# Sample attention under the K and V heads, heads computed half by half over three PSUM banks, another order at the gate's end, and 23 instead of 18 extra weight slots

## The edit

The score pages are placed after the units 33 to 46 (u's row blocks and K heads) and the value pages after 53 to 63 (V heads), each with four page buffers, where before both were under va with five and seven. A K or V head no longer has two banks of its own out of two pairs: both units' first half of the columns is computed into one bank, then both units' second half into the next, with banks 2, 3 and 4 in turn. q's first row block comes one head earlier. The weight slots grow from 18 to 23 extra ones, and the first of them open in va. The gpm and x_own loads and the stores of v move from SyncE's queue to GpSimd's. At the gate's end the mixer's first half runs before the last units of va, and each half of the gate is finished by itself.

```diff
--- before.py
+++ after.py
@@ -67,7 +67,7 @@
 PER_F = KF // KU
 PER_KV = KD // GK
-ROW_HEADS = (4, 4, 5, 6)
+ROW_HEADS = (3, 4, 5, 6)
...
@@ -89,13 +89,20 @@
 U_DN = U_UP + N_UP * PER_D
 UNITS = U_DN + NBLK_D * PER_F
-RAW, HI = 6, 4
-EXTRA_KEYS, EXTRA_X, EXTRA_HI = 5, 8, 2
-EXTRA_DONE = 5
-EXTRA = EXTRA_KEYS + EXTRA_X + EXTRA_DONE
-U_EXTRA = U_WO + RAW
-PSLOTS = 5
-VSLOTS = PSLOTS + 2
+RAW, HI, EXTRA_HI = 6, 4, 2
+X_ONE, KEYS, X_ZERO = 5, 4, 8
+AT_X_ONE = U_VA + RAW
+AT_KEYS = AT_X_ONE + X_ONE
+AT_QBLK = AT_KEYS + KEYS + 4
+AT_X_ZERO = U_WO + 13
+AT_V = AT_X_ZERO + X_ZERO
+AT_U = AT_V + 1
+AT_WM = AT_U + 1
+AT_VT = AT_WM + 1
+EXTRA = X_ONE + KEYS + 1 + X_ZERO + 1 + 1 + 1 + 2
+KSLOTS, VSLOTS = 4, 4
 DMA_SCRATCH = 16512
 TPB = BLK // P
...
@@ -291,11 +300,14 @@
     root_one = sb("root_one", [M, 1])
     assert top[1] <= 229344, top
-    slot_of, unit_before = place_units(RAW, U_EXTRA, limit_x + [UNITS] * (EXTRA_KEYS + EXTRA_DONE))
+    slot_of, unit_before = place_units(
+        RAW,
+        [AT_X_ONE] * X_ONE + [AT_KEYS] * KEYS + [AT_QBLK] + [AT_X_ZERO] * X_ZERO + [AT_V, AT_U, AT_WM] + [AT_VT] * 2,
+        [U_WO - 1] * 3 + [U_UP - 1] * 2 + [UNITS] * (KEYS + 1) + limit_x + [UNITS] * 5)
     times_filled = [slot_of[:u + 1].count(slot_of[u]) for u in range(UNITS)]
-    raw_at = [raw_ring + 4 * UNIT * i for i in range(RAW)] + extra_x + extra_keys + [u_at, qblk_at, wm_at] + [
...
     def value_at(n):
-        return min(ET_AT + 2 + n // 3, U_WO - 1)
+        return ET_AT + 2 + 2 * n // 3
     TAIL = U_WO + HI - 1
     HTAIL = U_UP + HI - 2
-    def value_slot(n):
-        return (n + PSLOTS) % VSLOTS
-    def value_fills(n):
-        return n // VSLOTS + 1 + (len(range(value_slot(n), PAGES, PSLOTS)) if value_slot(n) < PSLOTS else 0)
     up_banks = [4, 5, 6, 7]
...
-            if u == U_EXTRA:
+            if u == AT_X_ONE:
+                sp.wait_ge(w_used, U_VA)
+            elif u == AT_KEYS:
+                sp.wait_ge(ps_ready, H)
+                sp.wait_ge(k_stored, 16)
+            elif u == AT_QBLK:
+                sp.wait_ge(pg_used, 2 * PAGES)
+            elif u == AT_X_ZERO:
                 sp.wait_ge(w_used, U_WO)
-                sp.wait_ge(pg_used, 2 * PAGES - VSLOTS)
-            elif u == U_EXTRA + EXTRA_X:
-                sp.wait_ge(kv_stored, 48)
-                sp.wait_ge(sO_ready, 1)
-            elif u == U_EXTRA + EXTRA_X + EXTRA_KEYS - 1:
+            elif u == AT_V:
                 sp.wait_ge(o_ready, 2)
-            elif u == U_EXTRA + EXTRA_X + EXTRA_KEYS:
+                sp.wait_ge(v_stored, 32)
+            elif u == AT_U:
...
-            if n >= PSLOTS:
-                pool.wait_ge(pg_used, n - PSLOTS + 1)
-            page(n, kpages, pg[:, n % PSLOTS, :], pg_landed[n % PSLOTS])
+            if n >= KSLOTS:
+                pool.wait_ge(pg_used, n - KSLOTS + 1)
+            page(n, kpages, pg[:, n % KSLOTS, :], pg_landed[n % KSLOTS])
         def value_page(n):
             if n == 0:
-                pool.wait_ge(wm_ready, H)
-                pool.wait_ge(ps_masked, H)
-                pool.wait_ge(vt_evac, H)
-                pool.wait_ge(vn_evac, 1)
-            elif VSLOTS - PSLOTS <= n < VSLOTS:
-                pool.wait_ge(pg_used, range(value_slot(n), PAGES, PSLOTS)[-1] + 1)
+                pool.wait_ge(qT_ready, 1)
+            elif n == 1:
+                pool.wait_ge(sn_ready, 1)
+            elif n == 2:
+                pool.wait_ge(sT_ready, 1)
             elif n >= VSLOTS:
                 pool.wait_ge(pg_used, PAGES + n - VSLOTS + 1)
-            page(n, vpages, vp[value_slot(n)][:], pg_landed[value_slot(n)])
+            page(n, vpages, vp[n % VSLOTS][:], vp_landed[n % VSLOTS])
         pool.wait_ge(idx_ready, 1)
-        pool.wait_ge(w_used, U_VA)
-        for n in range(PSLOTS):
+        pool.wait_ge(x_sum, 4)
+        for n in range(PAGES):
             key_page(n)
-        for n in range(VSLOTS - PSLOTS):
+        for n in range(PAGES):
             value_page(n)
-        for n in range(PSLOTS, PAGES):
-            key_page(n)
-        for n in range(VSLOTS - PSLOTS, PAGES):
-            value_page(n)
+        pool.wait_ge(vt_evac, H)
+        pl.dma_start(v_out, V[HALO:NQ, 0, :, :]).then_inc(v_stored, 16)
...
+            at(PAGE_AT[4 * g + 3] + 3, s_scores, g)
+        at(U_V + 3, s_exps)
+        at(ET_AT + 2, s_columns)
+        at(U_VA + 8, s_values)
         at(last_of(U_VA, 0) + 2, va_rows, 0)
         at(last_of(U_VA, 0) + 2, va_roots, 0)
         at(U_WO, va_rows, 1)
         at(U_WO, va_roots, 1)
-        at(TAIL, s_values)
-        for i in range(2):
-            at(TAIL, o_norm, i)
-            at(TAIL, o_roots, i)
-        for p in range(4):
-            at(TAIL, mix_high, p)
+        at(TAIL, mix_high, 0)
+        at(TAIL, o_norm, 0)
+        at(TAIL, o_roots, 0)
+        at(TAIL, o_norm, 1)
+        at(TAIL, mix_high, 1)
...
@@ -1166,11 +1161,21 @@
             head = next(n for n in range(2 * H) if kv_at(n) <= u < kv_at(n) + PER_KV)
             i = u - kv_at(head)
-            pe.wait_ge(w_lo, u + 1)
-            if i == 0 and head >= 3:
-                pe.wait_ge(kv_evac, head - 2 if head < 5 else head - 1)
-            kv_half(u, head, i, 0)
-            kv_half(u, head, i, 1).then_inc(w_used, 1)
+            if i == 0:
+                pe.wait_ge(w_lo, u + 1)
+                if head == 3:
+                    pe.wait_ge(kv_evac, 1)
+                elif head > 3:
+                    pe.wait_ge(kv_evac, head - 1)
+                kv_half(u, head, 0, 0)
+                pe.wait_ge(w_lo, u + 2)
+                kv_half(u + 1, head, 1, 0)
+            else:
+                if head > 3:
+                    pe.wait_ge(kv_evac, head)
+                kv_half(u - 1, head, 0, 1).then_inc(w_used, 1)
+                kv_half(u, head, 1, 1).then_inc(w_used, 1)
         def row_sums():
...
@@ -1377,22 +1394,22 @@
             at(score_at(h) + 2, v_turn, h)
         at(VN_AT, v_new_turn)
         for n in range(PAGES):
-            at(page_at(n), s_scores, n)
-        at(LAST_PAGE, s_new)
+            at(PAGE_AT[n], s_scores, n)
+        at(U_V, s_new)
         at(ET_AT, s_turn)
+        for n in range(PAGES):
+            at(value_at(n), s_values, n)
+        at(VN_AT + 3, s_new_values)
+        at(U_WO - 3, mixer, 0)
         end = U_WO - 1
-        for n in range(PAGES):
-            if n == VA_PAGE:
-                at(end, o_prompt, 0)
-            at(value_at(n), s_values, n)
+        at(end, o_prompt, 0)
+        at(end, o_sample, 0)
+        at(end, mix_turn, 0)
         at(end, o_prompt, 1)
-        for i in range(2):
-            at(end, o_sample, i)
-        for j in range(2):
-            at(end, mixer, j)
-        for p in range(3):
-            at(end, mix_turn, p)
-        at(U_WO + 1, mix_turn, 3)
+        at(end, mixer, 1)
+        at(end, o_sample, 1)
+        for p in range(1, 4):
+            at(U_WO + p - 1, mix_turn, p)
         at(U_UP - 1, h_turn)
         for b in range(N_UP):
```

More of the change, by code:

```diff
@@ L109, with place_units @@
 C_ALL = C_BS + H
-def place_units(ring, first, limits):
+def place_units(ring, firsts, limits):
     slots = ring + len(limits)
@@ L118, in place_units @@
     for u in range(UNITS):
-        free = [i for i in range(slots) if i < ring or (u >= first and u <= limits[i - ring])]
+        free = [i for i in range(slots) if i < ring or firsts[i - ring] <= u <= limits[i - ring]]
         i = min(free, key=lambda n: (had[n], n))
@@ L161, in build @@
     a = [x_at + 2 * KD * XH * 4, 0]
-    pg_at = a[0]
-    pg = sb("pg", [P, PSLOTS, H * P], at=a)
+    x_one = [x_at + 2 * KD * XH * 4 + 4 * UNIT * i for i in range(X_ONE)]
+    a[0] += X_ONE * 4 * UNIT
     vaA = sb("vaA", [M, H * HD], at=a)
     vaB = sb("vaB", [PREV, H * HD], at=a)
-    gva_at = a[0]
     gva = sb("gva", [P, H * HD], at=a)
-    O_sb = nc.alloc_sbuf_tensor_at("O_sb", [DT, H * HD], F32, offset=gva_at)
     assert a[1] <= x_end
@@ L175, in build @@
     hl = sb("hl", [P, KD, M], F32R, at=a)
+    assert x_one[2] < a[0] - 2 * KD * M * 4 <= x_one[3]
     h_sb = sb("h_sb", [M, D], at=a)
@@ L185, in build @@
     pair_size = 2 * TPB * M * 4
-    extra_x = [x_at + 4 * UNIT * i for i in range(EXTRA_X)]
-    limit_x = [U_UP + 2 * PER_D * (4 * UNIT * i // pair_size) + PER_D for i in range(EXTRA_X - 1)] + [U_UP]
-    a = [extra_x[-1], 0]
+    x_zero = [x_at + 4 * UNIT * i for i in range(X_ZERO)]
+    limit_x = [U_UP + 2 * PER_D * (4 * UNIT * i // pair_size) + PER_D for i in range(X_ZERO - 1)] + [U_UP]
+    a = [x_zero[-1], 0]
     assert x_at + KF // TPB * pair_size <= a[0]
@@ L191, in build @@
     cvv = [sb(f"cvv{i}", [P, TPB, M], at=a) for i in range(2)]
-    assert max(a[1], extra_x[-1] + 4 * UNIT) <= x0_end
+    assert max(a[1], x_zero[-1] + 4 * UNIT) <= x0_end
     r2_at = top[0]
@@ L197, in build @@
     a = [r2_at, 0]
-    ee = nc.alloc_sbuf_tensor_at("ee", [NQ, 2, SEQ], F32, offset=r2_at)
+    vnew = nc.alloc_sbuf_tensor_at("vnew", [DT, H * HD], F32, offset=r2_at)
```

(163 more changed lines are left out.)

32 lines of the change are left out of this document (10 added, 22 removed).

## The program it belongs to

```python
z = rmsnorm(x, g_pre_mix) @ w_in                    # 2048 -> 5120
u, va, q, k, vb = split(z)                          # 1024 columns each
u = gelu(u); va = rmsnorm(gelu(va), g_v_a)
a_out = u * (tril(w_s) @ va + b_s)                  # chunks of 128 rows
w = softmax(q1 k1 / 8) - lam * softmax(q2 k2 / 8)   # 8 heads, two halves of 64
o = w @ v                                           # samples: keys and values of 16 pages of 128 and the 8 new rows
mix = concat(a_out, (1 - lam_init) * rmsnorm(o, g_subln)) @ w_out
h = x + rmsnorm(mix, g_post_mix)
c = causal_dwconv(hist, rmsnorm(h, g_pre_ffn) @ w_up)   # 2048 -> 2 * 5632
y = h + rmsnorm((gelu(c_gate) * c_val) @ w_down, g_post_ffn)
```

## Where the time went without the edit

| | before |
|---|---|
| median of three runs | 874.3 us (873.35 to 878.03) |
| the profiled execution: its time, its span | 871.08 us, 869.1 us |
| spans of the eight cores | 853.0 to 869.1 us |
| mean granted TensorE clock | 0.962 to 0.976 |
| TensorE, VectorE, ScalarE busy | 786.6, 614.8, 494.9 us |
| DMA | 224.07 MB, mean 258 GB/s |
| first matmul of w_out starts | 389.03 us |

### One profiled run, no edit

One profiled execution on the slowest core, in us unless ns is written; L12 is line 12 of the kernel. 1 busy time (PEld: TensorE's weight loads), 2 busy tenths in 40 slices (PEclk: granted clock), 3 DMA queues, 4 the chain that ended last, 5 costly groups with the idle time before them and its releaser, 6 DMA issues.

```text
span 869.1 us, 11925 instructions; the slowest of 8 cores (853.0 to 869.1 us)
## 1 busy us (share of the span) xinstructions
PE 786.6 (91%) x4622; PEld 550.9 (63%) x4622; DVE 614.8 (71%) x814; ACT 494.9 (57%) x653; POOL 45.4 (5%) x60
## 2 busy tenths in 40 slices
PE   4999999999999479887789999999999999999994
PEld 4985777999998247664455555555555555566552
DVE  5976545264555115164799999999999999987784
ACT  6725455232334016156467787777768767877672
POOL 0300000000002322400000000000000000000000
PEclk9999999999999779998789999999999999999998
DMA  8727567224223976899998999999999999999990
GB/s 256 237 75 248 208 222 242 78 81 100 73 74 125 323 244 242 278 324 296 264 344 299 308 330 336 327 334 329 335 335 325 331 330 339 333 334 332 333 354 35
DMA packets 63717, 224.07 MB, mean 258 GB/s; under 512 B 8813, under 2 KB 9273, under 8 KB 63433
## 3 DMA queue, kind: packets, MB, share of 16 engines
q1 hardware_dynamic: 59021, 206.51, 72.3%
q0 software_dynamic: 4640, 16.81, 5.8%
HBM read 221.86 MB, written 1.43 MB: 257 GB/s over the span
## 4 chain that ended last, share of the span: by engine, by line
PE 49%; DMA 30%; DVE 13%; SPq 3%; ACT 2%; issue 2%; POOL 1%; DVEq 0%; ACTq 0%; POOLq 0%
DMA out_hist<-up_sb 14%; PE pb L1220 9%; PE pb L1221 8%; PE pb L1222 8%; DVE wl L839 7%; DMA wraw<-in_wstream 7%; PE pb L1139 6%; PE pb L1140 6%; PE pb L1141 6%; DMA pg<-in_kpages,idx 4%; DMA gpm<-in_gpm 2%; DMA xr<-in_xall 2%; DVE acc L835 2%; ACT wh L587 1%; DMA vp<-in_vpages,idx 1%
## 5 line engine op out<-in xcount | busy, mean ns | idle before, releaser
L839 DVE TENSOR_TENSOR wl<-wraw,wh 128x1024 fp32r<-128x1024 f32 x376 | 446.5, 1221 | 82.4 <-ACT wh L587 80.7
L587 ACT ACTIVATE wh<-wraw 128x1024 fp32r<-128x1024 f32 x376 | 379.8, 1052 | 120.3 <-PE pb L1141 47.8
L1139 PE MATMUL pb<-xh,wh 128*128 128x260 f32 x512 | 147.7, 288 | 15.2 <-DVE xl L829 11.2
L1220 PE MATMUL pb<-wh,hh 128*76 128x512 f32 x352 | 142.6, 405 | 6.9 <-DVE wl L839 5.2
L1140 PE MATMUL pb<-xl,wh 128*128 128x260 f32 x512 | 145.8, 285 | 0.0
L1141 PE MATMUL pb<-xh,wl 128*128 128x260 f32 x512 | 145.8, 285 | 0.0
L1222 PE MATMUL pb<-wl,hh 128*76 128x512 f32 x352 | 138.9, 395 | 0.0
L1221 PE MATMUL pb<-wh,hl 128*76 128x512 f32 x352 | 138.8, 394 | 0.0
L1139 PEld LDWEIGHTS pb<-xh,wh 128*128 128x128 f32 x512 | 97.4, 190 | 23.3 <-DVE wl L839 16.2
L1140 PEld LDWEIGHTS pb<-xl,wh 128*128 128x128 f32 x512 | 97.5, 191 | 0.0
L1141 PEld LDWEIGHTS pb<-xh,wl 128*128 128x128 f32 x512 | 97.4, 190 | 0.0
(11 more groups left out here) (170 smaller groups left out, 686.8 us busy)
## 6 DMA issues: line engine op xcount, KB each, us to landing
wraw<-in_wstream SPq DMA_DIRECT2D x376, 512.0 KB, 15.6
xr<-in_xall SPq DMA_DIRECT2D x8, 524.0 KB, 12.7
out_hist<-up_sb SPq DMA_DIRECT2D x44, 4.0 KB
gpm<-in_gpm SPq DMA_DIRECT2D x1, 608.0 KB
x_own<-in_xown SPq DMA_DIRECT2D x1, 608.0 KB
gpf<-in_gpf SPq DMA_DIRECT2D x1, 608.0 KB
out_y<-y_sb SPq DMA_DIRECT2D x4, 152.0 KB
gva<-in_gva SPq DMA_DIRECT2D x1, 512.0 KB, 12.3
```

The costliest lines, as they stand in the source:

```text
L587: sc.activation(wh[hi_of[u]][:], wraw[slot_of[u]][:], ACT.Copy).then_inc(w_hi, 1)
L839: v.tensor_tensor(wl[slot_of[u]][:], wraw[slot_of[u]][:], wh[hi_of[u]][:].bitcast(F32), ALU.subtract).then_inc(w_lo, 1)
L1139: mm(out, whi, xhi, start=first, stop=False)
L1220: mm(out, xhi, whi, start=first, stop=False)
```

## Expected

Bounds: TensorE in the heads, TensorE with idle waits and low clocks in sample attention, full DMA engines from w_out on. 874 - 23 (earlier w_out) - 10 (prefetch and gpm wait) = 841 us, range 824 to 860.

## Timing with the edit

Faster: a run takes 3.4% less time than it did.

The changed kernel takes 844.16 us (median; before 874.14 us beside it): a ratio of 0.9663, 95% interval 0.9643 to 0.9683, so 30 us less. The profiled execution has a span of 842.6 us on its slowest core, where before had 869.1.

The account below looks back on a forecast made before the run.

Parts of the forecast that it names:

- Moving the pages under the K and V heads removes 33 us of idle and slow-clock time and gives 10 back: 268 to 392 us: about 22 us idle and 11 us by clock can go; 4 us gate latency, 6 us K's row blocks returned.
- So w_out starts 23 us earlier: Start of w_out: about 23 us earlier, near 366 us instead of 389.
- At w_out's start 13 units are loaded instead of 6, worth 11 us: Start of w_out: about 13 weight units loaded instead of 6, 7 x 1.58 = 11 us of transfers done before.
- The wait for gpm goes: Just after sample attention in va: VectorE's 11.4 us wait for gpm should mostly go.
- Both together bring 10 us more: After w_out's start: loaded units, engine limit and gpm wait together count 10 us more, as gains overlap on the same queue.
- TensorE and VectorE would bound the full part after 6% more speed: Full part: TensorE busy 56.3 and VectorE 55.8 of 60 us, so not more than 6% goes faster before they bound it.
- The way to a slower kernel, pages missing their places and the clock falling to 0.83 under the heads: K and V heads: TensorE stands, 30 us lost against 23 won, prefetch gone, 881 us; slower by over 0.5% given 0.05.

## Looking back

### Why the prediction was right

The forecast was 841 us with 824 to 860; measured were 844.2 us, 30 us less than before. The main cause of the 30 us: from w_out on (weight units 80 to 375) the time is set by the weight transfers (DMA share 0.99 to 1.00 at 331 GB/s; with VectorE's work in w_up cut to 20 of 60 us and a third of TensorE's matmuls left out the kernel took 857.8 us against 857.0), and the change puts the weight queue ahead by 20 us as that part begins (unit 100 issued at 363.6 instead of 383.5 us) and keeps it from stopping in it. It can be ahead because the 16.8 MB of pages, their waits and their buffers are out of the va stage. Five weight slots that this opens there are worth 13.6 us, and the gpm load's new queue 7 to 10 us, each shown by a run with that part alone taken back.

- *Moving the pages under the K and V heads removes 33 us of idle and slow-clock time and gives 10 back.* Right in size for that part: from weight unit 16 to w_out's start 306.6 us became 283.6 us, 23.0 less, and TensorE's idle time and lost clock from 94 us to w_out fell by 26 us on the slowest core. The page matmuls came cheap, 0.54 us a page of scores. TensorE waited for no page, and its clock stayed at 1.00 under the heads.
- *So w_out starts 23 us earlier.* Too much by 7 us: it starts 15.6 us earlier (median of cores; 18 on the slowest). The prediction did not look at the start of the kernel, where q's first row block now comes one head earlier and the norm's sums wait until both units of K head 2 have had their first half. The changed kernel and, below it, the kernel before from 40 to 60 us (us; busy time and instructions of TensorE, its weight loads, VectorE, ScalarE and GpSimd; granted clock; DMA share; GB/s):

```profile
40.00:60.00 20.00, 15.61 (x107) 15.16 (x106) 12.59 (x6) 2.98 (x5) 3.49 (x12) 0.83 0.13 47
```

```profile
40.00:60.00 20.00, 18.26 (x145) 17.80 (x145) 18.42 (x12) 3.62 (x5) 3.93 (x13) 1.00 0.26 87
```

  TensorE is busy 15.6 instead of 18.3 us, at clock 0.83 instead of 1.00, and the queue carries 47 instead of 87 GB/s, as no slot comes free. Unit 16 starts 7.4 us later. Which of the two edits costs how much of it was not tried.
- *At w_out's start 13 units are loaded instead of 6, worth 11 us.* This step failed as it was put. By w_out's start 14 units had landed in the kernel before, not 6, and 16.5 in the changed one, so the lead grew by 2.5 units, worth 4 us at 1.57 us each, and not by 7. In both kernels 102 units are issued by then; the count does not differ, the time does. Before, the 19 us between va's last matmul and w_out's first (369.5 to 389.0 us) gave the queue its lead; now these are 12 us (359.1 to 370.9), and five slots that open in va give it. With these five slots alone taken away 91 units were issued and 10.5 landed by w_out's start, and the kernel took 13.6 us longer (870.6 against 857.0 us). The slots lie where the page buffers were under va, so they are a fruit of the move.
- *The wait for gpm goes.* Right: VectorE waited 11.4 us for it before and does not now. The loads of gpm and x_own moved alone in the kernel before gave 0.9925 (0.987 to 0.998), 6.6 us; put back alone in the changed kernel they cost 7 to 10 us, 9.4 us by the span. The move carries no byte less: gpm lands 12.4 us after its issue, where on SyncE's queue, issued only after the 18 extra units, it took 21.4 us, and while the engines stood for it the weight queue had no free slots. The Trainium skill ("DMA: Bandwidth & Descriptors", section "Issuing engines are not separate DMA queues") says that transfers issued by different engines run on the same 16 DMA engines and interleave; the traces agree, 326 GB/s at a DMA share of 1.02 from 371 to 392 us, where gpm and x_own come in on GpSimd's queue beside the weights (core 0), and 331 in w_up without them. What is won is the place in the order.
- *Both together bring 10 us more.* Nearly right as a sum, though made of wrong parts: from w_out's start to the end the cores gained 7.7 us, 9.1 in w_out less 1.4 later.
- *TensorE and VectorE would bound the full part after 6% more speed.* It never came to that; the transfers bound it at 1.56 to 1.57 us a unit before and after. With a third of TensorE's matmuls and most of VectorE's splitting left out in w_up, its 176 units took 275.5 us against 275.9. TensorE then stood 66.7 us of 244 us, with VectorE, for small stores to out_hist that land behind the weight units. The same page of the Trainium skill gives, in "Specifications", about 358 GB/s as the limit of memory for one core; the slowest cores' traces stay below it, at 327 to 332 GB/s from 520 to 640 us with all eight cores streaming. In single stretches of about 21 us it is passed: 388 GB/s on core 7 of the kernel before, near its end.
- *The way to a slower kernel, pages missing their places and the clock falling to 0.83 under the heads,* did not happen.

Of 30 us the runs show about 13 from the slots and 7 to 10 from gpm. The other 7 to 10 us are put down to the shorter va and gate themselves less the later start; this is a remainder between runs on different chips, and neither the gate's new order nor the heads' new order was tried alone. The prediction's total is so close partly by luck: its 23 us were 15.6 on the median core, its 10 us were 7.7, and the times gained 3.5 us more than the spans of the slowest cores in the two profiles (30 against 26.5).

### What to carry to other kernels

When the end of a kernel is bound by a stream of transfers, ask of every earlier stage how many units it lets the stream issue, and at what time; here five more slots in an earlier stage were worth 13.6 us at the end. Moving other traffic into stages that leave the DMA engines half idle paid twice here, by its own wait and by the buffers that it frees for prefetch. A small load that an engine in order needs soon must not stand behind a deep prefetch, as its wait also fills the slots and stops the stream. The same holds for a small store whose buffer is needed again: when an engine idles in such a stage, look whether it waits for a weight unit or for a store behind the units.

### What was not expected of the hardware

- Work taken off two engines in a transfer-bound stage brought nothing, not even a quicker use of the lead: 275.5 against 275.9 us for 176 units. VectorE's wait for the 4 KB stores to out_hist rose from 9.4 to 73.6 us in 244 us instead.
- A loss of transfers in va (about 20 us of issue at unit 100) was first felt 85 us later, at 456 to 480 us, as an idle TensorE at granted clock 0.79, behind a store that took 22.3 us to land.
- Eight score matmuls of 128 x 32 by 128 x 128 float32 took 0.54 us a page together, though the profile lists 0.27 us for each of their 16 records, as they overlap in the trace.
